# Cached keys of a paged decoder: three rounded matmul passes in place of full-precision ones

## What was changed

The page and the weights are each split into a rounded high part and the rounded rest, and a pair's keys are the sum of three rounded products: high by high, high by low and low by high. ScalarE makes a pair's high half in one of three buffers, and GpSimd then takes it from the page, in place, to leave the low half. The query's columns stand in four columns before or behind the up-projection's 256, by turns. The maximum over partitions goes to a DRAM buffer and back to every partition by two DMAs that GpSimd begins, and VectorE reduces the 128 values per head. Exponents, sums and values of a sequence move one or two pairs later. GpSimd's pooling windows are spread over the first three sequences. From the second sequence on, SyncE begins eight of the sixteen natural pages and GpSimd the other eight, in two groups of four.

```diff
-        mat = sb("mat", [P, NMAT])
+        mat, mat_r = twin("mat", [P, NMAT])
...
-        wuq_b = sb("wuq_b", [P, 2, 2, 260])
-        qt = sb("qt", [P, 2, B, H])
+        wuq = sb("wuq", [P, 2, 2, 264], F32R)
+        qt = sb("qt", [P, 2, 2, B, H], F32R)
...
+        page_hi = [area_r[:, NZ + KD + 8:NZ + KD + 10, :].rearrange("p k t -> p (k t)")[:, 0:512],
+                   mat_r[:, M_UKT:M_UKT + 512], mat_r[:, M_UKT + 512:M_UKT + 1024]]
+        def high_of(b, n):
+            return page_hi[(b * (PAGES // 2) + n) % 3].rearrange("p (g c) -> p g c", g=2)
+        tops = nc.dram_tensor("sequence_maxima", (P * H,), FP32, kind="Internal").ap()
+        all_tops = [xg_f[:, 1536:2048], y[:, 2 * T:2 * T + 512]]
...
                         sp.dma_start(latT[:, pg, :], src[:, 0:256]).then_inc(lt_in[pg // 4], 16)
+                        if b and pg in (13, 15):
+                            if pg == 13:
+                                sp.wait_ge(sems["lat_used"], at["lat_used"].free())
+                            for pn in range(8, 12) if pg == 13 else range(12, PAGES):
+                                sp.dma_start(lat[:, b % 2, pn, :], pages[bass.ds(at_page[pn] * DEPTH + l, 1), :, 256:544]
+                                             .rearrange("a p n -> p (a n)")).then_inc(lat2_in[b % 2], 16)
...
+                def page_low(b, n):
+                    wait_ge(sems["page_hi"], at["page_hi"].next())
+                    pool.tensor_tensor(latT_r[:, 2 * n:2 * n + 2, :], latT[:, 2 * n:2 * n + 2, :], high_of(b, n).bitcast(FP32),
+                                       ALU.subtract).then_inc(sems["page_lo"], 1)
+                page_low(0, 0)
...
+                page_low(0, 1)
+                page_low(0, 2)
...
-                step(pool.tensor_tensor(wa[:, :, 1:400], ue[:, :, 1:400], ue[:, :, 0:399], ALU.add))
-                src = wa
-                for g, w in enumerate((2, 4, 8, 16)):
-                    c, r = g // 2, 64 * (g % 2)
-                    if g:
-                        dst = wb if src is wa else wa
-                        step(pool.tensor_tensor(dst[:, :, w - 1:400], src[:, :, w - 1:400],
-                                                src[:, :, w // 2 - 1:400 - w // 2], ALU.add))
-                        src = dst
+                def window(g):
+                    w, c, r = 2 << g, g // 2, 64 * (g % 2)
+                    src, dst = (wb, wa) if g % 2 == 0 else (wa, wb)
+                    if g == 0:
+                        src = ue
+                    step(pool.tensor_tensor(dst[:, :, w - 1:400], src[:, :, w - 1:400], src[:, :, w // 2 - 1:400 - w // 2], ALU.add))
+                    src = dst
                     step(pool.tensor_copy(pooled[r:r + 64, c, 0:TP], src[r:r + 64, c, 16:272]))
                     step(pool.tensor_copy(pooled[r:r + 64, c, TP:T],
                                           src[r:r + 64, c, 272:400].rearrange("p (b j) -> p b j", b=B)[:, :, 15]))
-                inv = con[:, C_INV:C_INV + 2 * T].rearrange("p (c t) -> p c t", c=2)
-                step(pool.tensor_tensor(pooled[:, :, :], pooled[:, :, :], inv, ALU.mult))
-                step(pool.tensor_tensor(pooled[:, :, :], pooled[:, :, :], z[:, UU:UU + 2, :], ALU.subtract))
-                pool.sem_inc(sems["pooled_ready"], 1)
...
-                def maximum():
+                def pooled_end():
+                    inv = con[:, C_INV:C_INV + 2 * T].rearrange("p (c t) -> p c t", c=2)
+                    step(pool.tensor_tensor(pooled[:, :, :], pooled[:, :, :], inv, ALU.mult))
+                    step(pool.tensor_tensor(pooled[:, :, :], pooled[:, :, :], z[:, UU:UU + 2, :], ALU.subtract))
+                    pool.sem_inc(sems["pooled_ready"], 1)
+                def tops_away():
                     wait_ge(sems["dec_max"], at["dec_max"].next())
-                    pool.partition_all_reduce(mx[:, :], mxp[:, :], P, bass.bass_isa.ReduceOp.max).then_inc(sems["dec_amax"], 1)
-                for b in range(1, B):
-                    at_page = page_numbers(mybir.EngineType.Pool, b * PAGES)
-                    wait_ge(sems["lat_used"], at["lat_used"].free())
-                    load(at_page, b % 2, range(PAGES))
-                    maximum()
-                maximum()
+                    pool.dma_start(tops.rearrange("(p h) -> p h", h=H), mxp[:, :]).then_inc(top_out, 16)
+                def tops_back(b):
+                    wait_ge(top_out, 16 * (l * B + b + 1))
+                    pool.dma_start(all_tops[b // 4], tops.unsqueeze(0).broadcast_to([P, P * H])).then_inc(top_in, 16)
+                for b in range(B):
+                    for n in range(PAGES // 2):
+                        if n + 3 < PAGES // 2:
+                            page_low(b, n + 3)
+                        elif b < B - 1:
+                            page_low(b + 1, n - 5)
+                        if b and n == 1:
+                            tops_away()
+                        elif b and n == 2:
+                            tops_back(b - 1)
+                        if n == 7 and b < B - 1:
+                            at_page = page_numbers(mybir.EngineType.Pool, (b + 1) * PAGES)
+                            wait_ge(sems["lat_used"], at["lat_used"].free())
+                            load(at_page, (b + 1) % 2, range(4))
+                        elif n == 0 and b:
+                            load(at_page, b % 2, range(4, PAGES // 2))
+                        if b == 0 and n == 1:
+                            window(0)
+                        elif b == 0 and n == 4:
+                            window(1)
+                        elif b == 1 and n == 3:
+                            window(2)
+                        elif b == 1 and n == 5:
+                            window(3)
+                        elif b == 2 and n == 3:
+                            pooled_end()
+                tops_away()
+                tops_back(B - 1)
...
+                act.wait_ge(layer_in, 64 * (l + 1))
+                f(wuq[:, 0, :, 4:260], w_uk, ACT.Copy).then_inc(sems["uk_hi"], 1)
...
+                def page_high(b, n):
+                    if n % 2 == 0:
+                        act.wait_ge(lt_in[n // 2], 64 * (l * B + b + 1))
+                    f(high_of(b, n), latT[:, 2 * n:2 * n + 2, :], ACT.Copy).then_inc(sems["page_hi"], 1)
+                page_high(0, 0)
...
+                act.wait_ge(sems["seq_in"], B * l + 1)
+                page_high(0, 1)
+                page_high(0, 2)
...
-                        f(psq[(at["pair_sum"].n - 1) % 3].rearrange("p (g c) -> p g c", g=2), ps[:, 4 + 2 * q:6 + 2 * q, 0:256],
+                        k0, s0 = (0, 256) if b % 2 else (4, 0)
+                        f(psq[(at["pair_sum"].n - 1) % 3].rearrange("p (g c) -> p g c", g=2), ps[:, 4 + 2 * q:6 + 2 * q, k0:k0 + 256],
                           ACT.Square).then_inc(sems["pair_sq"], 1)
-                        f(sc[:, b % 2, 2 * pair:2 * pair + 2, :], ps[:, 4 + 2 * q:6 + 2 * q, 256:260], ACT.Copy).then_inc(sems["pair_sc"], 1)
+                        f(sc[:, b % 2, 2 * pair:2 * pair + 2, :], ps[:, 4 + 2 * q:6 + 2 * q, s0:s0 + 4], ACT.Copy).then_inc(sems["pair_sc"], 1)
+                        if pair + 3 < PAGES // 2:
+                            page_high(b, pair + 3)
+                        elif b < B - 1:
+                            page_high(b + 1, pair - 5)
                         if b and pair == 1:
                             d_power(of_decode, P, 64)
-                        if b and pair == 3:
+                        if b and pair == 5:
                             exp(b - 1)
...
-                            act.wait_ge(lat_in[b % 2], 16 * PAGES * (l * (B // 2) + b // 2 + 1))
+                            act.wait_ge(lat_in[b % 2], natural_by_pool(l, b))
+                            if b:
+                                act.wait_ge(lat2_in[b % 2], natural_by_sp(l, b))
+                                act.sem_inc(passed["act"], 1)
...
-                    step(v.tensor_copy(wuq_b[:, b % 2, :, 256:260], qt[:, :, b, :]))
+                    step(v.tensor_copy(wuq[:, :, :, 260 * (b % 2):260 * (b % 2) + 4], qt[:, :, :, b, :]))
...
-                        for s in range(2):
-                            step(v.tensor_copy(wuq_b[:, s, :, 0:256], w_uk))
+                        wait("uk_hi")
+                        step(v.tensor_tensor(wuq[:, 1, :, 4:260], w_uk, wuq[:, 0, :, 4:260].bitcast(FP32), ALU.subtract))
...
                 at["unit_hi"].skip()
-                freed(v.tensor_copy(qt[:, :, :, :], tile()[:, 0:64].rearrange("p (c h b) -> p c b h", c=2, h=H)))
+                t = tile()[:, 0:64].rearrange("p (c h b) -> p c b h", c=2, h=H)
+                step(v.tensor_copy(qt[:, 0, :, :, :], t))
+                freed(v.tensor_tensor(qt[:, 1, :, :, :], t, qt[:, 0, :, :, :].bitcast(FP32), ALU.subtract))
...
-                def exponents():
-                    wait("dec_amax")
+                def exponents(b):
```

(63 more changed lines are left out.)

## What the kernel has to compute

```python
def _mla(c_q, c_kv, k_rope_raw, pos_new, past_latent, past_krope, pos_past,
         g_q_lat, w_uq, g_kv_lat, w_uk, w_uv, g_qk_q, g_qk_k):
    ...
    latent = jnp.concatenate([past_latent.astype(latent_new.dtype), latent_new], axis=1)
    krope = jnp.concatenate([past_krope.astype(k_rope_raw.dtype), k_rope_raw], axis=1)
    ...
    k_nope = jnp.einsum('bsc,chd->bshd', latent, w_uk)
    v = jnp.einsum('bsc,chd->bshd', latent, w_uv)
    k = jnp.concatenate([k_nope, jnp.broadcast_to(krope[:, :, None, :], (B, S, MLA_HEADS, QK_ROPE))], axis=-1)
    k = _rmsnorm(k, g_qk_k)
    k = jnp.concatenate([k[..., :QK_NOPE], _rope(k[..., QK_NOPE:], pos_k)], axis=-1)
    o = _causal_attend(q, k, v, pos_new, pos_k, QK_HEAD ** -0.5)
    ...

def _pool_mix(u_ext, n_prev, start_pos, w_pool, pool_scale):
    ...
    for gi, w in enumerate(POOL_WINDOWS):
        lo = jnp.maximum(hi - w, 0)
        c0, c1 = gi * POOL_GROUP, (gi + 1) * POOL_GROUP
        s = cs[:, hi, c0:c1] - cs[:, lo, c0:c1]
        cnt = jnp.minimum(w, pos + 1).astype(jnp.float32)
        outs.append(s / cnt[None, :, None] - u_new[:, :, c0:c1])
    ...
```

## Where the time went without the edit

| | |
|---|---|
| time, median of 3 runs | 1233.16 us (1230.97 to 1237.22) |
| profiled execution | 1237.98 us, its span 1235.8 us |
| PE (TensorE) busy | 1194.3 us, 97% |
| DVE (VectorE) busy | 795.0 us, 64% |
| ACT (ScalarE) busy | 507.2 us, 41% |
| POOL (GpSimd) busy | 199.1 us, 16% |
| chain that ended last | PE 77%, DVE 9%, DMA 4%, ACT 3%, issue 3% |

### One profiled run, no edit

The page is one execution under the profiler, slowest core; times in us unless marked ns, Lnnn a source line. Parts: engine busy times, 40 slices in busy tenths (PEclk is TensorE's granted clock), DMA queues, the critical chain, the costliest instruction groups (busy, mean ns, idle before and its releaser), DMA issues.

```text
span 1235.8 us, 23860 instructions
## 1 busy us (share of the span) xinstructions
PE 1194.3 (97%) x9164; PEld 1080.2 (87%) x9164; DVE 795.0 (64%) x1343; ACT 507.2 (41%) x923; POOL 199.1 (16%) x342
## 2 busy tenths in 40 slices
PE   6999999989999999999999999999999989999998
PEld 6977877879997899999999777777998969999998
DVE  6577676686755776654455857766767567766441
ACT  5232433354442555544332324244344344655331
POOL 2262432510000000000014632343000000000000
PEclk9899999999999999999998999999999999999999
DMA  9534765754579545445474556567445983555452
GB/s 368 200 94 149 228 187 170 243 187 142 217 297 363 193 167 193 174 174 199 174 255 154 181 158 180 168 204 248 172 150 203 362 353 137 174 189 182 175 189 81
DMA packets 76623, 248.28 MB, mean 201 GB/s; under 512 B 11440, under 2 KB 46592, under 8 KB 56416
## 3 DMA queue, kind: packets, MB, share of 16 engines
q1 hardware_dynamic: 61120, 195.13, 44.5%
q0 software_dynamic: 13424, 45.47, 11.4%
q10 hardware_dynamic: 1968, 6.18, 1.3%
HBM read 239.50 MB, written 7.46 MB: 200 GB/s over the span
## 4 chain that ended last, share of the span: by engine, by line
PE 77%; DVE 9%; DMA 4%; ACT 3%; issue 3%; PEld 2%; POOLq 0%; DVEq 0%; POOL 0%; SPq 0%; PEldq 0%; ACTq 0%
PE ps L1504 49%; PE ps L1513 19%; DMA ring<-in_units 4%; DVE ring_r L797 2%; PE ps L1799 2%; PEld ps L1504 2%; PE ps L1962 1%; DVE ssn L1141 1%; DVE xg_r L813 1%; DVE rB L820 1%; ACT big_r L477 1%; DMA big<-in_pages 1%; ACT qkA L477 1%; ACT xg L477 1%; PE ps L1838 0%
## 5 line engine op out<-in xcount | busy, mean ns | idle before, releaser
L1513 PE MATMUL ps<-wuq_b,latT 128*128 128x260 f32 x1024 | 248.8, 394 | 2.9 <-ACT sc L477 2.9
L1504 PE MATMUL ps<-qkA_r,ring_r 128*128 128x264 f32 x864 | 248.6, 288 | 0.0
L1513 PEld LDWEIGHTS ps<-wuq_b,latT 128*128 128x128 f32 x1024 | 193.4, 194 | 47.4 <-issue 13.3
L398 POOL DMA_DIRECT2D big<-in_pages x256 | 138.7, 542 | 210.4 <-DVEq L761 180.2
L1504 PEld LDWEIGHTS ps<-qkA_r,ring_r 128*128 128x128 f32 x864 | 166.2, 192 | 0.0
L1504 PE MATMUL ps<-big_r,ring_r 128*128 128x264 f32 x512 | 145.5, 284 | 0.0
L797 DVE TENSOR_TENSOR ring_r<-ring,latT_r 128x2048 fp32r<-128x2048 f32 x41 | 94.0, 2292 | 58.6 <-ACT latT_r L477 57.8
L477 ACT ACTIVATE latT_r<-ring 128x2048 fp32r<-128x2048 f32 (+1 forms) x43 | 80.6, 1875 | 103.1 <-DMA ring<-in_units 103.1
L1504 PE MATMUL ps<-xg_r,latT_r 128*128 128x264 f32 (+1 forms) x384 | 110.3, 287 | 0.0
L477 ACT ACTIVATE qkA<-ps 128x512 f32<-128x512 f32 x86 | 51.0, 594 | 140.1 <-PE ps L1513 139.8
L1504 PE MATMUL ps<-qkA_r,latT_r 128*128 128x264 f32 x320 | 93.7, 293 | 9.7 <-DVE xg_r L813 9.4
(11 more groups left out here) (378 smaller groups left out, 2818.1 us busy)
## 6 DMA issues: line engine op xcount, KB each, us to landing
ring<-in_units SPq DMA_DIRECT2D x133, 1024.0 KB, 4.8
big<-in_pages POOLq DMA_DIRECT2D x256, 144.0 KB, 3.3
latT<-in_pages SPq DMA_DIRECT2D x256, 128.0 KB, 2.8
big<-in_units SPq DMA_DIRECT2D x12, 1024.0 KB, 10.1
mat<-in_mats POOLq DMA_DIRECT2D x2, 2048.0 KB, 12.1
mat<-in_units SPq DMA_DIRECT2D x4, 1024.0 KB, 7.9
xg<-in_memt SPq DMA_DIRECT2D x2, 1024.0 KB, 6.2
out_mk<-latT ACTq DMA_DIRECT2D x2, 1024.0 KB, 4.2
```

What stands on the lines that cost most here:

```text
L398: pool.dma_start(lat[:, s, pg, :], pages[bass.ds(at_page[pg] * DEPTH + l, 1), :, 256:544] .rearrange("a p n -> p (a n)")).then_inc(lat_in[ ...
L1504: ins = mm(out, a(i, k), b(j, k), start=first and k + n == 0, stop=last and k == KD - 1 and n == 2)
L1513: ins = mm(out, a, b, start=i == 0, stop=i == len(pairs) - 1)
```

## Timing with the edit

New time over old: 1.102, so slower.

The changed kernel takes 1359.75 us (median of four runs, 1357.7 to 1364.2) against 1234.72 us before (median of four): 1.102 times as long, interval 1.0978 to 1.1062. The profiled execution has a span of 1356.0 us.

A forecast was written before the change was run, and what follows sets the result against it. TensorE was taken to bound the key stage where the change acts. Shorter passes save some 60 us, less 14 us for waits, leaving 46 us: predicted 1187 us, range 1164 to 1216.

The forecast's parts named there:

- The gain of the shorter passes: TensorE's key stage: twelve rounded instructions a pair take 1.4 us, saving about 0.47 us, some 60 us over 128 pairs.
- the allowance of a quarter of the gain: Taken off TensorE's 60 us gain for waits on the low half and on the maxima: 14 us.
- busy shares: Three engines beside TensorE's key stage would each be 80 to 90% full, in order, with three pages of slack.
- GpSimd's price: GpSimd's added subtraction per pair, by its 128x528 row of 1.3 us: 10 us a sequence.
- Three smaller prices: ScalarE's copies 72 us over 128 pairs; GpSimd about 17 us of a sequence; VectorE's added reduction 0.7 us per sequence.
- The rival: GpSimd, waiting for maxima and a free buffer, sets about 24 us a sequence, about 1245 us; chance of slower 0.08.

## Review

### Why the prediction was wrong

The forecast was 1187 us, faster, from a gain of 60 us on TensorE less 14 us for waits. Measured was 1359.75 us against 1234.72 us.

**The main cause.** Two additions of the change delay the softmax of a sequence, and TensorE, which takes its work in a fixed order, stands still for it: the way of the maxima through DRAM, for which GpSimd waits too, and GpSimd's subtractions, which hold up VectorE. Taken away one by one they save 59 us (no maximum at all, with VectorE's reduction of it: 1300.42 us) and 54 us (subtraction cut to 8 of 512 columns: 1306.19 us); taken away together they save 124 us and the time is that of before (1235.72 us). A third, smaller cause is that exponents, sums and values were moved later: with the two others away, the old places save another 28 us (1208.14 us). From 1234.72 us, the steps towards the change are: shorter passes with everything else out of the way -27 us, whole subtractions +65 us, later places +27 us, maxima by DMA +59 us.

The first step also leaves out the maximum, which the kernel before has, so the -27 us are not the passes alone. No run has both the whole function and a short way of the maxima. ScalarE's copies, SyncE's share of the natural pages and the spread pooling were not tried by themselves; they are all in the run of 1208.14 us.

**What the delays did to TensorE.** Between the run of 1208.14 us and the change, which have the same 9676 matmuls, TensorE's idle time grew by 105 us (53.6 to 158.9 us) and its busy time by 44 us (1152.8 to 1197.1 us). ScalarE's wait ahead of the exponents tells the delay: 19.3 us over the kernel before, 18.4 us in the run of 1208.14 us, 93.2 us in the change. With the subtractions whole, the maximum away and the softmax in its old places (1273.55 us) it is 40.7 us. The maxima also make the low halves late, since GpSimd waits for them in its order: TensorE waits 36.0 us for low halves in the change, 10.0 us with no maximum.

In that run of 1273.55 us TensorE does not wait at the values but mostly at the transposes just ahead of them, whose input ScalarE makes behind the exponents: 24.9 us, against 10.3 us with the subtractions cut. It also waits 8.3 us for low halves, and its busy time is 28 us longer than with them cut (1180.8 against 1152.8 us).

**The gain of the shorter passes was real but taken too large.** A rounded product runs at 0.12 us as forecast. But the forecast set this steady pace, 1.4 us for a pair's twelve products, against full-precision pairs of 1.75 to 1.95 us, and the longer ones of these include the end of the last product. Taken alike, with their ends, the products of the keys are busy for 248.8 us before and 210.3 us in the run of 1208.14 us, 1.94 and 1.64 us a pair: 0.30 us in place of the 0.47 us that was used, some 38 us in place of 60. TensorE's whole busy time fell from 1194.3 to 1152.8 us there, and its idle time grew by 12 us, which makes the 29 us between the two spans. At the transposes of the rotary keys TensorE waited 10.3 us there and 3.8 us before, which is about half of the 12; what the rest is was not tried by itself.

**The step that failed: the allowance of a quarter of the gain, 14 us, for waits on the low halves and the maxima.** The three delays measured 65, 27 and 59 us. The allowance was set by busy shares: each of VectorE, ScalarE and GpSimd would be 80 to 90% full, so it would nearly keep up. In the first key stage they were emptier than that, 73%, 41% and 50% busy (of a stage that had become longer), and still late. What counts in this stage is the latency from the maxima to the values, in a ring of sequences: the scores of a sequence follow its keys, its values stand behind six or seven pairs of the next sequence, and they free the buffer of natural pages for the one after. Before, the exponents left the line early enough that TensorE did not wait for them. After, the maxima per partition were ready at 200.05 us in one sequence and the values began at 212.64 us, when TensorE had stood idle for 5.61 us.

**GpSimd's price was right for GpSimd and missed what it does to VectorE.** The subtraction was forecast at about 1.3 us from a like operation and takes 1.33 us. But beside it VectorE's operations with two operands in SBUF, and its copy of the query's columns, take longer: a small operation on 128x64 goes from 0.22 to 1.47 us in the mean, and a copy of 0.17 us took 3.64 us across three subtractions in a row. VectorE's busy time rises by 74 us over the kernel (791.9 to 865.9 us with the subtractions cut and whole), and these operations stand on the chain from scores to exponents. The Trainium skill, SBUF — State Buffer, section "Who interferes with whom", says that VectorE instructions with two SBUF inputs contend with a GpSimd instruction that reads SBUF, that copies and casts can, and that reductions on this chip never do; the trace agrees on the first, on the copy of the query's columns, which the profile lists as a cast, and on the reductions, at 685 and 686 ns.

Three smaller prices were off by little beside this. ScalarE's 128 copies of 0.6 us are 77 us and not 72, and its busy time rose by 66 us. GpSimd was busy for 15.6 us of a sequence, not 17. VectorE's added reduction takes 1.05 us, not 0.7.

**The rival was on the right side, and right in a part of the mechanism.** It had GpSimd, with its waits for the maxima ahead of the next subtractions, set the pace at about 24 us a sequence, for 1245 us. These waits are there: of the 36.0 us for low halves 26 go with the maximum. But they are the smaller part, and GpSimd did not set the pace: it was busy 133.5 us of the 265 us of the first key stage, half of it, and a sequence lasted 30.5 us, by waits.

**The lower clock went with the waits.** In the first key stage the granted clock was 0.89 of full speed, against 0.98 before; over the kernel it was 0.942, and 0.986 in the run of 1208.14 us. The values that began at 212.64 us, behind 5.61 us of standing still, ran at 0.50, the lower of the clock's two levels (1.2 GHz); the window of these values reads (us, then busy us of PE, PEld, DVE, ACT and POOL with instructions, clock, DMA share, GB/s):

```profile
212.60:216.30 3.70, 3.66 (x34) 1.66 (x34) 2.40 (x5) 0.82 (x3) 1.27 (x1) 0.50 0.02 4
```

The matmuls of the values in this stage took 0.63 us each by the median in place of 0.38 us; in the run of 1208.14 us, in which TensorE did not wait there, they took 0.38 us again.

### What to carry to other kernels

Before work is moved from a full engine to idle ones, follow the longest chain of small steps that passes through the engines that get it, and compare its length with the time until the in-order engine comes to its end; busy shares do not show it. Work on GpSimd beside a VectorE that handles two SBUF operands was paid twice here, and what is read from the profile is whether VectorE's small operations keep their mean. A trip of a reduction through DRAM is about 6 us of landing in this kernel (2.5 and 3.8 us by the median, up to 12 us in one sequence), and needs that much slack, not only a free queue.

### What the runs showed of the hardware beyond that

In this kernel GpSimd's reduction over partitions was cheap where it stood among DMA issues, and dear where it stood among elementwise operations. The run that shows it is the change with the reduction put back in place of the two DMAs, so that a subtraction stands before and after each reduction; the kernel took 1445.73 us. A reduction took 0.39 us. GpSimd's profile lists instructions named MODIFY_POOL_CONFIG at the start of the pauses, here under the lines of the reductions, in the kernel before and in this run:

```profile
L449 POOLq MODIFY_POOL_CONFIG  x4: 7/11/11, 103.7 to 711.3; - x4
L494 POOLq MODIFY_POOL_CONFIG  x32: 11/11/11, 108.1 to 1082.5; - x32
```

They come in pairs. In the kernel before, of the 16 reductions only the first of each layer, which follows the pooling's elementwise work, has a pair ahead of it, and it starts 6.0 us behind the pair. In this run all 16 have one, and so has the first elementwise operation behind each. From such a pair to the reduction pass 6.0 us by the median, and to the elementwise operation 7.4 us. So GpSimd stood still twice in each sequence when the kind of its work changed; of the pauses the profile puts 143.7 us ahead of the reductions and 75.3 + 28.4 = 103.7 us ahead of the subtractions to no engine. The change itself has one such pair in the whole kernel.

The Trainium skill, GPSIMD Engine Reference, section "Instruction dispatch", says that the first call to a freshly loaded kernel on GpSimd pays about 6 us for loading its code without an instruction in the profile. The trace agrees with the 6.0 us ahead of the reductions; the 7.4 us in the other direction are longer, and here the price comes at every change of work, not once.
